# Squares added before they are summed, a GpSimd step in the first expert choice, and another order at the end of attention

## The diff under test

1. VectorE adds the four blocks of squares of each group together (`add_squares`), so the sum over them is two products instead of eight for every prompt tile; it is made after the first part of the output product. For the sample tile it stays eight.
2. In the choice for tile 0 GpSimd makes the second of the three 16x50 passes of each head (`first_hot`), with two buffers; VectorE reduces a head's result when it has come to the next head. The halves of the last two pairs of heads come before one "sums" step for both.
3. The last two parts of the output product of prompt tile 7 move behind streams 4 and 5 on TensorE, their residuals to streams 5 and 6 on VectorE, and the store of that tile behind the last loads of the streams. The keys' scores of tile 0 go to a buffer of their own.
4. TensorE turns the expert numbers ahead of the sample's squares and its output product, and VectorE copies them ahead of `out_rms`.

```diff
+FIRST = SELECTION[:18] + [("halves", k, l) for k in (2, 3) for l in range(4)] + [("sums", 2, 2)]
+FIRST += [(step, k, h) for k in (2, 3) for h in range(2) for step in ("best", "experts")]
...
-for s in SELECTION:
+for s in FIRST:
...
+OUT_ORDER_LAST = ((0, 0, 6), (0, 1, 7), (1, 0, 2), (1, 1, 3))
...
# sync
                 load_query_weights(3)
-                store_h(NT_PROMPT - 1)
                 for b in range(2, STREAMS + 2):
...
+                store_h(NT_PROMPT - 1)
                 store_h(NT_PROMPT)
# gpsimd
-                pool.wait_ge(wo_psum, 4 * NT_PROMPT)
+                pool.wait_ge(ssq_psum, NT_PROMPT)
...
+                for l in range(H):
+                    hot = first_hot[l % 2]
+                    pool.wait_ge(first_spots, l + 1)
+                    pool.tensor_tensor(hot, hot, expert_of[:, l, :].unsqueeze(1).broadcast_to([P, TOPK, CAND]), ALU.mult)\
+                        .then_inc(first_picked, 1)
# scalar
                         if t == 0 and k == 0:
-                            act.wait_ge(h_stored, 16 * NT_PROMPT)
+                            act.wait_ge(s_psum, 8 * NT_PROMPT)
# vector
+                def add_squares(t, g):
+                    dve.wait_ge(sq_ready, 2 * t + g + 1)
+                    ch.mark(dve.tensor_tensor(xn[:, 4 * g:4 * g + 2, :], xn[:, 4 * g:4 * g + 2, :], xn[:, 4 * g + 2:4 * g + 4, :], ALU.add))
+                    ch.settle()
+                    dve.tensor_tensor(xn[:, 4 * g, :], xn[:, 4 * g, :], xn[:, 4 * g + 1, :], ALU.add).then_inc(sq_summed, 1)
...
+                def first_expert(l):
+                    dve.wait_ge(first_picked, l + 1)
+                    dve.tensor_reduce(eidx[:, TOPK * l:TOPK * (l + 1)], first_hot[l % 2], AX_X, ALU.add).then_inc(eidx_ready, 1)
...
-                    if step == "experts":
+                    if step == "experts" and t == 0:
+                        l = QSP * k + h
+                        ch.mark(dve.tensor_copy(fi[:, l, :], fi_u[:, l, :]))
+                        if l:
+                            first_expert(l - 1)
+                        ch.settle()
+                        dve.tensor_tensor(first_hot[l % 2], rank.unsqueeze(1).broadcast_to([P, TOPK, CAND]),
+                                          fi[:, l, :].unsqueeze(2).broadcast_to([P, TOPK, CAND]), ALU.is_equal).then_inc(first_spots, 1)
+                    if step == "experts" and t:
...
                         normalise(t, m)
+                        if m == 6:
+                            add_squares(t, 0)
...
                     keys(t + 1)
+                    add_squares(t, 1)
                     out_rms(t)
...
-                residual(NT_PROMPT - 1, 2)
                 dve.wait_ge(bias_s_in, 16)
                 stream(0)
-                residual(NT_PROMPT - 1, 3)
...
                     for step, *k in FIRST_AT[b][1]:
                         route(0, step, *k)
+                    if b in (5, 6):
+                        residual(NT_PROMPT - 1, b - 3)
                 route(0, "shift")
+                first_expert(H - 1)
+                route(0, "turned")
                 out_rms(NT_PROMPT)
-                route(0, "turned")
                 route(0, "gates")
# tensor
-                    if t:
-                        out_squares(t - 1)
                     tr(SSQ, 0, z[:, 3 * AW:Z_IN]).then_inc(qkT_psum, 1)
...
                 def out_squares(t):
                     for g in range(2):
+                        if t < NT_PROMPT:
+                            pe.wait_ge(sq_summed, 2 * t + g + 1)
+                            mm = pe.matmul(PS[:, SSQ, 2 * P + g:2 * P + g + 1], xn[:, 4 * g, :], ones, start=True, stop=True)
+                            continue
...
-                    for i in range(3):
+                    for i in range(3 if t + 1 < NT_PROMPT else 2):
                         out_project(t, i)
+                        if i == 0:
+                            pe.wait_ge(kT_ready, 2 * t + 4)
+                            out_squares(t)
...
-                    out_project(t, 3)
+                    if t + 1 < NT_PROMPT:
+                        out_project(t, 3)
...
+                    if b in (4, 5):
+                        if b == 4:
+                            pe.wait_ge(q_ready, 4)
+                            pe.wait_ge(key_ready, 4)
+                        out_project(NT_PROMPT - 1, b - 2)
                 stream_values(STREAMS - 1)
+                route(0, "turn_experts")
                 out_squares(NT_PROMPT)
                 out_project(NT_PROMPT, 0)
-                route(0, "turn_experts")
                 out_project(NT_PROMPT, 1)
```

More of the change, by code:

```diff
@@ L331, in build @@
         ssq_psum = sem("ssq_psum")
+        sq_summed = sem("sq_summed")
         sso_ready = sem("sso_ready")
@@ L373, in out_place @@
         def out_place(t, i):
+            if t == NT_PROMPT - 1:
+                return OUT_ORDER_LAST[i]
             return (OUT_ORDER if t < NT_PROMPT else OUT_ORDER_SAMPLE)[i]
@@ L415, in build, with key_scores @@
         left = shared[:, 0:D]
+        s_first = arena_t[:, STATE_AT - 2 * D:STATE_AT - D].rearrange("p (a b) -> p a b", a=8)
+        def key_scores(t):
+            return s_sb if t else s_first
+        first_hot = [onehot, x2[:, 0:TOPK * CAND].rearrange("p (a b) -> p a b", b=CAND)]
         sv = carve(16, TOPK)
@@ L455, in build @@
         eidx_ready = sem("eidx_ready")
+        first_spots = sem("first_spots")
+        first_picked = sem("first_picked")
         gate_ready = sem("gate_ready")
@@ L789, in route @@
                         at = 4 * (k % 2)
-                        act.copy(s_sb[:, at:at + 4, :].rearrange("p a b -> p (a b)"), PS[:, keys_in, :])\
+                        act.copy(key_scores(t)[:, at:at + 4, :].rearrange("p a b -> p (a b)"), PS[:, keys_in, :])\
                            .then_inc(key_ready, 1)
@@ L999, in top16 @@
                     ch.mark(dve.max_index(idx[:, 8:16], values[:, 8:16], left))
+                def first_expert(l):
+                    dve.wait_ge(first_picked, l + 1)
+                    dve.tensor_reduce(eidx[:, TOPK * l:TOPK * (l + 1)], first_hot[l % 2], AX_X, ALU.add).then_inc(eidx_ready, 1)
                 def route(t, step, k=0, h=0):
                     p = t % 2
-                    hs = slice(QSP * k, QSP * (k + 1))
+                    groups = h or 1
+                    hs = slice(QSP * k, QSP * (k + groups))
                     if step == "norm":
@@ L1027, in route @@
                             ch.pass_on()
-                        top16(sv[:, l, :], s_left, s_sb[:, 4 * (k % 2) + h, :], si_u[:, l, :])
+                        top16(sv[:, l, :], s_left, key_scores(t)[:, 4 * (k % 2) + h, :], si_u[:, l, :])
                         ch.settle()
@@ L1032, in route @@
                     if step == "sums":
-                        ch.mark(dve.tensor_copy(si[:, 4 * k:4 * k + 4, :], si_u[:, 4 * k:4 * k + 4, :]))
+                        ch.mark(dve.tensor_copy(si[:, 4 * k:4 * (k + groups), :], si_u[:, 4 * k:4 * (k + groups), :]))
                         ch.settle()
@@ L1046, in route @@
                                     a = v4[:, hs, 0, i:i + m]
-                                    b = v4[:, hs, 1, 0:1].broadcast_to([P, QSP, m])
+                                    b = v4[:, hs, 1, 0:1].broadcast_to([P, QSP * groups, m])
                                 else:
-                                    a = v4[:, hs, 0, i:i + 1].broadcast_to([P, QSP, w])
+                                    a = v4[:, hs, 0, i:i + 1].broadcast_to([P, QSP * groups, w])
                                     b = v4[:, hs, 1, 0:w]
@@ L1215, in out_squares @@
                     for g in range(2):
+                        if t < NT_PROMPT:
+                            pe.wait_ge(sq_summed, 2 * t + g + 1)
+                            mm = pe.matmul(PS[:, SSQ, 2 * P + g:2 * P + g + 1], xn[:, 4 * g, :], ones, start=True, stop=True)
+                            continue
                         pe.wait_ge(sq_ready, 2 * t + g + 1)
                         for k in range(4):
-                            squares_of = xn if t < NT_PROMPT else sq_s
+                            squares_of = sq_s
                             mm = pe.matmul(PS[:, SSQ, 2 * P + g:2 * P + g + 1], squares_of[:, 4 * g + k, :], ones,
@@ L1332, in stream_values @@
                     if b == 0:
-                        pe.wait_ge(h_ready, 4 * NT_PROMPT)
+                        pe.wait_ge(h_ready, 4 * NT_PROMPT - 2)
                     for j in range(4):
@@ L1404, in route @@
                             pe.wait_ge(w_query_in[k], 16)
-                            if k == 0:
-                                pe.wait_ge(h_ready, 4 * NT_PROMPT - 2)
                         if l == 0 and k == 0:
@@ L1428, in route @@
                         pe.wait_ge(eidx_ready, H * t + H)
+                        pe.wait_ge(h_ready, 4 * NT_PROMPT)
```

## What the kernel has to compute

```python
def merge_heads(oa, ob, ga, gb, w_out):
    return jnp.concatenate([rms_norm(oa, ga), rms_norm(ob, gb)], axis=-1) @ w_out

# per layer, for the prompt (hp) and the sample (hs)
hp = hp + merge_heads(oa, ob, out_norm_a_g[l], out_norm_b_g[l], w_out[l])
hp = hp + peer_ffn(rms_norm(hp, norm2_g[l]), w_query[l], sub_keys[l], expert_u[l], expert_v[l])

# peer_ffn, a block of 128 positions
q = (xb @ w_query).reshape(PEER_BLOCK, PEER_HEADS, 2, D_HALF)
s = jnp.einsum('thpd,hpkd->thpk', q, sub_keys)
sv, si = lax.top_k(s, PEER_TOPK)
cand = sv[:, :, 0, :, None] + sv[:, :, 1, None, :]
cidx = si[:, :, 0, :, None] * N_KEYS + si[:, :, 1, None, :]
fv, fi = lax.top_k(cand.reshape(PEER_BLOCK, PEER_HEADS, -1), PEER_TOPK)
eidx = jnp.take_along_axis(cidx.reshape(PEER_BLOCK, PEER_HEADS, -1), fi, axis=-1)
g = jax.nn.softmax(fv, axis=-1)
a = jnp.einsum('thkd,td->thk', expert_u[eidx], xb)
out = jnp.einsum('thk,thkd->td', g * gelu(a), expert_v[eidx])
```

## The kernel as it stood

| | us |
|---|---|
| median of 3 runs | 3664.3 (3664.07 to 3666.43) |
| profiled execution, its own time | 3663.87 |
| its span in the profile | 3662.1 |
| PE / DVE / ACT / POOL busy | 3141.5 / 2311.2 / 717.1 / 1105.3 |
| chain that ended last, DMA | 48% of the span |
| chain that ended last, PE | 35% of the span |
| data moved | 1275.60 MB, mean 348 GB/s |

### Profiler output for the unedited kernel

The page is one execution under the profiler, slowest core; times in us unless marked ns, Lnnn a source line. Parts: engine busy times, 40 slices in busy tenths (PEclk is TensorE's granted clock), DMA queues, the critical chain, the costliest instruction groups (busy, mean ns, idle before and its releaser), DMA issues.

```text
span 3662.1 us, 47755 instructions
## 1 busy us (share of the span) xinstructions
PE 3141.5 (86%) x17638; PEld 1392.5 (38%) x17895; DVE 2311.2 (63%) x6107; ACT 717.1 (20%) x2373; POOL 1105.3 (30%) x1177
## 2 busy tenths in 40 slices
PE   8999999888888878978887898888788888877776
PEld 4455557543334324423432442343234334422222
DVE  2333434768757766875786677577667767865444
ACT  2334344311121111111111111111111111111111
POOL 0000000133333333333333333333333333333332
PEclk9999999799999999999999999999999999999999
DMA  5000115399999999999999999999999999999997
GB/s 218 35 18 27 37 32 187 139 412 421 421 421 419 418 413 414 421 412 421 415 415 416 416 415 411 420 418 414 414 418 417 414 417 417 414 414 418 420 418 325
DMA packets 192682, 1275.60 MB, mean 348 GB/s; under 512 B 21056, under 2 KB 24768, under 8 KB 44608
## 3 DMA queue, kind: packets, MB, share of 16 engines
q0 software_dynamic: 165888, 1208.03, 79.9%
q1 hardware_dynamic: 26560, 64.49, 4.9%
HBM read 1260.12 MB, written 12.32 MB: 347 GB/s over the span
## 4 chain that ended last, share of the span: by engine, by line
DMA 48%; PE 35%; DVE 8%; issue 5%; POOL 4%; ACT 1%; DVEq 0%; POOLq 0%; SPq 0%; ACTq 0%
DMA arena<-in_experts,arena 47%; PE PS L1367 10%; PE PS L1196 8%; PE PS L1381 7%; POOL arena L654 4%; PE PS L1290 3%; DVE arena L988 3%; PE PS L1179 2%; PE PS L1279 1%; PE PS L1239 1%; PE PS L1413 1%; DVE arena L1063 1%; DVE arena L1066 1%; DVE arena L1069 1%; PE PS L1219 0%
## 5 line engine op out<-in xcount | busy, mean ns | idle before, releaser
L1367 PE MATMUL PS<-arena 128*128 128x512 bf16 x6655 | 1617.9, 382 | 470.1 <-DVE arena L988 448.7
L988 DVE CUSTOM_DVE_ANT_0 arena<-arena,PS 128x1024 f32<-128x1024 f32 x1152 | 1396.4, 1221 | 873.0 <-DMA arena<-in_experts,arena 578.4
L654 POOL DMA_INDIRECT arena<-in_experts,arena x1152 | 1084.7, 942 | 1941.0 <-PE PS L1381 1575.8
L1367 PEld LDWEIGHTS PS<-arena 128*128 128x128 bf16 x6912 | 611.1, 98 | 1479.4 <-DVE arena L988 878.0
L1381 PE MATMUL PS<-arena 128*32 128x512 f32 x4608 | 560.4, 605 | 14.9 <-ACT arena L879 14.9
L873 ACT ACTIVATE arena<-arena 128x4 f32<-128x4 f32 x288 | 59.2, 205 | 2157.0 <-DVE arena L988 2157.0
L1196 PE MATMUL PS<-arena 128*128 128x512 f32 (+1 forms) x720 | 308.0, 565 | 11.8 <-DMA arena<-in_w_in 7.9
L1413 PEld LDWEIGHTS PS<-arena 128*128 128x128 f32 x2304 | 266.7, 192 | 101.6 <-issue 101.6
L1413 PE MATMUL PS<-arena 128*128 128x128 f32 x2304 | 289.8, 281 | 0.0
L879 ACT ACTIVATE arena<-arena 128x1 f32<-128x1 f32 x1152 | 244.9, 283 | 9.6 <-ACT arena L873 0.2
L1381 PEld LDWEIGHTS PS<-arena 128*32 128x32 f32 x4608 | 121.2, 110 | 314.0 <-issue 177.9
(11 more groups left out here) (124 smaller groups left out, 1527.8 us busy)
## 6 DMA issues: line engine op xcount, KB each, us to landing
arena<-in_experts,arena POOLq DMA_INDIRECT x1152, 14.6
arena<-in_w_in SPq DMA_DIRECT2D x8, 1024.0 KB, 11.8
arena<-in_w_query SPq DMA_DIRECT2D x4, 2048.0 KB, 16.2
arena<-in_xT SPq DMA_DIRECT2D x9, 512.0 KB, 3.9
h_scratch<-arena SPq DMA_DIRECT2D x9, 512.0 KB, 2.7
arena<-h_scratch SPq DMA_DIRECT2D x9, 512.0 KB, 7.9
out<-arena SPq DMA_DIRECT2D x9, 512.0 KB, 8.4
arena<-in_x_prompt SPq DMA_DIRECT2D x8, 512.0 KB, 3.6
```

What stands on the lines that cost most here:

```text
L654: pool.indirect_dma_start(out=uv[r], out_offset=None, in_=experts, in_offset=bass.IndirectOffsetOnAxis(ap=expert_T[t % 2][:, tok:tok + 1], ...
L988: dve.tensor_tensor_reduce(uv[r][:, 0:D], uv[r][:, 0:D], xb(n), 1.0, 0.0, ALU.mult, ALU.add, a_dot[(n // 4) % 2][:, n % 4:n % 4 + 1]).then ...
L1367: mm = pe.matmul(PS[:, 2 + 2 * (n % 2) + c, :], pick[:, tok:tok + 1].broadcast_to([P, P]), parts[t % 2][k][:, 512 * c:512 * c + 512], star ...
```

## Measured

About level: a run takes 0.29% less time than it did.

The changed kernel takes 3654.0 us (3652.9 to 3655.3, 9 runs) against 3664.3 us before (3662.6 to 3668.3 in the 9 runs beside it): a ratio of 0.9971, with a 95% interval of 0.9961 to 0.9981. That is 10.3 us less. The profiled execution took 3655.1 us, its span is 3653.3 us, 8.8 less than before.

A forecast was written before the change was run, and what follows sets the result against it. Gathers run back to back at about 415 GB/s from about 740 us, so the end moves with the loading of tile 1's residual, when the ring begins to turn. 9 + 3 + 6 = 18 us less gives 3646.5 us; range 3637 to 3656.

The forecast's parts named there:

- The squares of seven tiles, 9 us: Prompt attention on TensorE: squares fall from 1.84 us a tile to about 0.5, seven tiles giving 7 x 1.3 = 9 us.
- strongest way to slower: Adds delay each tile's last-head scores (12 us), products between streams delay VectorE, TensorE waits: about 3672 us; slower 0.03.
- The last expert number at 694.5 us on the clock of the kernel before: Streams, VectorE as the chain: last expert number at 694.5 us on the old clock, against 704.8.
- 5.7 of earlier start: Streams: the moved products start VectorE's work about 5.7 us earlier.
- eight passes of 0.99: Streams: each head gives up one VectorE pass of 0.99 us.
- 1.7 for the joined sums: Streams: the joined sums save VectorE about 1.7 us.
- less 1.5 and 1.6: Streams, costs on VectorE: moved residuals 1.5 us, the wait for GpSimd's last pass about 1.6 us.
- TensorE waits some 8 us for the numbers: After the last stream's values: TensorE, turning the numbers ahead of the squares, waits there some 8 us.
- The sample's output product ends 3 us earlier: Sample tile: the output product ends at 713.7 us instead of 716.7, which is 3 us.
- Store and load of the residual 6 us shorter: Behind the sample's product: store and load, 8.8 and 8.2 us beside the first six gathers, shrink by 6 us together.
- The gathers' head start: The first six gathers start some 10 us earlier and are mostly through when the residual is stored.

## Looking back

### Why the prediction was right in its range and too large by 8 us

The time, 3654.0 us, lies in the forecast range of 3637 to 3656, near its upper end, and faster was right. The main cause of the 10.3 us is the added squares: the first scores of the last prompt tile began at 513.2 us instead of 522.3, and a kernel with this part alone took 3655.4 us (ratio 0.9970, where the whole change has 0.9971). The rest of the change brought the numbers of the experts 9 us earlier but gave next to nothing, because TensorE waited 7.2 us for them ahead of the sample's output product, and because the store and the load of the residual behind that product did not get shorter. The forecast of 18 us was three terms, 9, 3 and 6; in the traces they are 9.1, 0.5 and 0.3.

Small differences between traces are counted here from the squares of prompt tile 6. Kernels that do the same up to there reach them at 504.8 to 506.0 us, with the shift there from tile 0 on.

- **The squares of seven tiles, 9 us: right.** Sixteen passes of TensorE in 1.84 us became four in 0.50, and a tile took 1.30 us less. VectorE's adds (0.42 and 0.29 us for a pair) hid in gaps, except in tile 7, where they stand in the chain. So the forecast's strongest way to slower, adds that hold up every tile by 1.5 us, did not come.
- **The last expert number at 694.5 us on the clock of the kernel before, where it had come at 704.8: right within 1.2 us, and partly by luck.** It came at 686.6 us, and with the 9.1 already gained that is 695.7. But the terms given for it (5.7 of earlier start, eight passes of 0.99, 1.7 for the joined sums, less 1.5 and 1.6) add up to 12.2 us and not to the 10.3 used, and two of them were too large. With GpSimd's pass put back on VectorE the kernel took 3661.2 us and the numbers came 4.8 us later; 6.3 was forecast for the passes less the wait. With the moved products put back they came 0.6 us later, where 4.2 was forecast: the streams ran 6.8 us ahead at first, but VectorE then waited 2.9 and 2.2 us for scores behind those products and made their two residuals of 0.75 there. Against the squares alone the numbers came 9.3 us earlier, so 3.9 us stay for the joined sums and the order of the steps, more than the 1.7 forecast; neither was run alone.
- **TensorE waits some 8 us for the numbers: right.** It waited 7.2 us. With the turning put back behind the product's first part the residual was stored 6.3 us earlier and the kernel took 3649.7 us (ratio 0.9954). So the early turning threw away most of the 9.3 us that the streams had gained.
- **The sample's output product ends 3 us earlier: this step failed by its size.** It gave 0.5 us (9.6 us, less the 9.1 of the squares). 1.2 us of the miss is the numbers, and 1.2 us is the stretch from the numbers to the residual: 20.4 us, where 19.2 was forecast by the durations of before. In that stretch TensorE's clock came back to full speed later than before, as the rows below show. The runs do not put that down to the wait: in the kernel with four gathers held, which is the same up to there and waits 7.6 us, the product took 15.25 us instead of 16.74, and without the wait squares and product together took 19.95 us, as with it.
- **Store and load of the residual 6 us shorter: this step failed, and is the largest miss.** They took 16.7 us after 17.0. The prediction had them slowed by the first six gathers. But before, those were issued from 709.3 to 716.7 us and the store ran from 717.5 beside them, and after, the last of them was moving only for the store's first 2 us, until about 710 us; the store took 8.8 us both times. Gathers 7 to 10 are let go by the same last product; the 7th went out 0.5 us before the store in the one kernel and 0.6 in the other. Held back until the load was through, they left the pair at 9.8 us, and the kernel took 3648.4 us (ratio 0.9949).

TensorE's granted clock (windows view: the stretch, its length, busy us and instructions of PE, PEld, DVE, ACT and POOL, then the granted clock as a share of full speed, the DMA share and GB/s). Before:

```profile
701.00:706.00 5.00, 5.00 (x10) 2.29 (x10) 3.94 (x9) 0.87 (x2) 0.00 (x0) 0.69 0.00 0
```

After:

```profile
692.00:697.00 5.00, 5.00 (x8) 2.07 (x7) 0.94 (x4) 0.00 (x0) 3.78 (x5) 0.60 0.77 257
697.00:702.00 5.00, 5.00 (x13) 2.28 (x12) 1.29 (x2) 0.00 (x0) 1.31 (x2) 1.00 1.01 424
```

With the turning behind the product's first part, and then with gathers 7 to 10 held:

```profile
685.00:690.00 5.00, 5.00 (x9) 2.09 (x8) 1.95 (x8) 0.66 (x2) 0.32 (x1) 0.61 0.00 0
```

```profile
692.00:697.00 5.00, 5.00 (x11) 2.15 (x10) 2.27 (x10) 0.00 (x0) 3.84 (x4) 0.80 0.59 184
```

A clock of 0.50 is the lower level, 1.2 GHz, and 1.00 is 2.4 GHz. A mean of 0.69 from 701 to 706 is about 3 us at the low level and 2 at full speed, so before the clock was back some 3 us into the product, which began at 701.2. After, the product began at 690.3, and a mean of 0.60 from 692 to 697 puts the clock back at about 696, nearly 6 us into it. By the same working it was back about 5 us into the product without the wait for the numbers (0.61, product from 684.1), and under 3 us with the wait and the gathers held (0.80, product from 691.3). What sets that moment stays open.

The gathers' head start paid nothing either. The first went out 18.1 us earlier, but the ring has ten buffers, and the 11th gather, which waits for the first weighed group and so for the loaded residual, went out 9.7 us earlier: the DMA engines stood still for 7 us ahead of it. That 9.7 us is what the span shows (8.8). In seven of the eight traces the span ends 2919.3 to 2920.7 us after the 11th gather has started, wherever the first one stood; in the eighth, with gathers 7 to 10 held, it is 2922.5.

### What to carry to other kernels

An engine works its steps in order. Where it gets a step that depends on another engine's last result, look at what stands behind it: here a hand-over put ahead of the long chain cost 6.3 us and did not even bring the first gather forward (691.3 us with it, 690.9 without). Where a stream of transfers is limited by bytes, ask when its first buffer is given back, not when its first transfer starts. Before pricing a small transfer, look for what the same event lets go beside it. And when two traces are compared for a microsecond, count from the last point up to which the kernels do the same.

### What the runs showed of the hardware

- A store of 0.5 MB and the load of 0.5 MB behind it took 16.0 to 17.5 us together in seven traces with four gathers of 1 MB issued beside them, the first some 0.6 us ahead of the store, and 9.8 us in the trace with those four held back. The load went from 7.9 us or more to 3.7; the store, 6.8 to 8.9 us, to 6.2 with only the tail of the first six gathers beside it, against a median of 2.6 us of all nine. The Trainium skill (DMA: Bandwidth & Descriptors, section on queues, rings and completion order) says that each DMA engine takes turns between the queues that have work, a packet at a time. The DMA view of the kernel after, 690 to 745 us, has packets of 7.3 KB on the mean for the gathers (the first line) and of 3.6 KB for store and loads (the second). By that rule and these sizes 0.5 MB would let 1 MB of gathers pass beside it, 1.6 MB at 415 GB/s or some 3.8 us, an estimate; the 8.75 us are more than these turns and stay in part unexplained.

```profile
q0 software_dynamic: 1987, 14.57, 67.9%
q1 hardware_dynamic: 576, 2.10, 9.3%
```

- GpSimd took 1.73 us for the 128x800 multiply that VectorE does in 0.99. While it ran, VectorE's small cast of 128x16 was stretched from 0.18 us (with the pass on VectorE) to 0.62 and ended as GpSimd's did. The Trainium skill (SBUF — State Buffer, "Who interferes with whom") has casts among the VectorE operations that can need the port pair shared with GpSimd, and the second comer waiting in full; the trace agrees. The max and match steps in the same stretch kept their times. It cost nothing here, since the next step, the reduce, reads GpSimd's result and could not have begun before it:

```profile
672.64 1.73 POOL L658 TENSOR_TENSOR arena<-arena 128x800 f32<-128x800 f32 x1 [30.46 <-DVE arena L1096]
...
673.78 0.62 DVE L1092 CAST arena<-arena 128x16 f32<-128x16 uint32 x1
674.41 0.99 DVE L1029 TENSOR_REDUCE arena<-arena 128x16 f32<-128x800 f32 x1
```
